# Casting weight loads, one PSUM ring of eight banks and a difference form of P*V in a fused RG-LRU and attention layer

## The edit

- The first load of each weight piece is one casting DMA on GpSimd's queue, float32 in HBM to bf16 in a ring slot; the staging buffers and all casts on ScalarE and VectorE are gone. The write to the scratch moves from GpSimd's to SyncE's queue (step `KS`).
- The ring has seven slots. A piece is loaded again only if it isn't among the most recent ones of the ring.
- All eight PSUM banks form one ring; scores take two tiles of it for each step.
- The transposed probabilities are used whole: the own part is no longer masked. The left part is, and it multiplies V(left) - V(own) in place of V(left); GpSimd makes this difference once a chunk.
- The factor 1/denominator is multiplied into the attention gate (step `SG`), so that one product reads the P*V tile where two steps followed each other.
- Convolutions and scans are done for two channel blocks at a time, interleaved.
- The last chunk, too, transposes probabilities and gated outputs by DMA.
- TensorE waits for h by tile of 128 tokens and for the merged tile by piece. The first four tiles of x are loaded into the buffers that hold the residual, which saves their second load.
- All order tables are new.

```diff
-NRING = 6
-NSTG = 6
+NRING = 7
+NBANK = 8

-XBAR = {"Ft": range(2, 8), "YT": range(2, 7), "T": range(2, 7)}
+XBAR = {"Ft": range(2, 8), "YT": range(2, 8), "T": range(2, 8)}

+    if ph == "S":
+        return [("s", ch, i, 0), ("s", ch, i, 1)]
...
-            ring[key] = (t, t % 6, t // 6)
+            ring[key] = (t, t % NBANK, t // NBANK)

     for ph, ch, i in order:
-        for p in pieces_of(ph, i):
-            if (ch, p) not in use_of:
-                use_of[ch, p] = len(uses)
+        ps = pieces_of(ph, i)
+        for p in ps:
+            recent = [u for u in range(max(0, len(uses) - NRING + len(ps) - 1), len(uses)) if uses[u] == p]
+            if recent:
+                u = recent[-1]
+            else:
+                u = len(uses)
                 uses.append(p)
                 last_tile.append(0)
-            last_tile[use_of[ch, p]] = ring[ring_tiles(ph, ch, i)[-1]][0]
+            use_of[ph, ch, i, p] = u
+            last_tile[u] = ring[ring_tiles(ph, ch, i)[-1]][0]

# SyncE
-                if u in convert:
-                    m = convert[u]
-                    for hf, done in ((0, "wca"), (1, "wcb")):
-                        k = (2 * m + hf) % NSTG
-                        if m >= NSTG // 2:
-                            e.wait_ge(S[done], m - NSTG // 2 + 1)
-                        e.dma_start(out=stage[k][:], in_=wP[uses[u], :, 4 * hf:4 * hf + 4, :].rearrange("p a b -> p (a b)")
-                                    ).then_inc(S["sg%d" % k], 16)
...
+            def keep_weights(k):
+                u = first_use[k]
+                s = u % NRING
+                e.wait_ge(S["wc%d" % s], 16 * nth[u])
+                e.dma_start(out=scr[uses[u]], in_=wring[s][:].rearrange("p a b -> p (a b)")).then_inc(S["kept%d" % uses[u]], 16)

# ScalarE
-                if ph == "C":
-                    k = 2 * i % NSTG
-                    e.wait_ge(S["sg%d" % k], 16 * (2 * i // NSTG + 1))
-                    wait_slot(e, first_use[i])
-                    e.activation(out=wring[first_use[i] % NRING][:, 0:4, :].rearrange("p a b -> p (a b)"), in_=stage[k][:],
-                                 func=AF.Identity).then_inc(S["wca"], 1)

# GpSimd
                 if ph == "C":
-                    p = pieces[i]
...
-                    e.wait_ge(S["wca"], i + 1)
-                    e.wait_ge(S["wcb"], i + 1)
-                    e.dma_start(out=scr[p], in_=wring[first_use[i] % NRING][:].rearrange("p a b -> p (a b)")).then_inc(S["kept%d" % p], 16)
+                    u = first_use[i]
+                    wait_slot(e, u)
+                    e.dma_start(out=wring[u % NRING][:].rearrange("p a b -> p (a b)"),
+                                in_=wP[uses[u]].rearrange("p a b -> p (a b)")).then_inc(S["wc%d" % (u % NRING)], 16)
...
+                    e.tensor_tensor(out=vdif[:], in0=vbuf[:, 0:4, :], in1=vbuf[:, 1:5, :], op=ALU.subtract).then_inc(S["vd"], 1)

# TensorE, P*V
-                                           rhs=vbuf[:, b + kb, c0:c0 + 64], start=(kb == 0), stop=(kb == 1))
+                                           rhs=(vbuf[:, b + 1, c0:c0 + 64] if kb else vdif[:, b, c0:c0 + 64]),
+                                           start=(kb == 0), stop=(kb == 1))

# VectorE
+                    whole = PT(U)[:, 8 + 4 * h:12 + 4 * h, :]
+                    left = PT(U)[:, 4 * h:4 * h + 4, :]
...
                     if xbar("T", ch):
                         wait_p(e, H)
-                        src = PT(U)[:, 8 + 4 * h:12 + 4 * h, :]
+                        e.tensor_tensor(out=left, in0=whole, in1=mask, op=ALU.mult).then_inc(S["pt"], 1)
...
-                    for kb in range(2):
-                        ins = e.tensor_tensor(out=PT(U)[:, 8 * kb + 4 * h:8 * kb + 4 * h + 4, :], in0=src,
-                                              in1=tri[:, kb:kb + 1, :].broadcast_to([128, 4, 128]), op=ALU.mult)
...
+                elif ph == "SG":
...
+                    e.scalar_tensor_tensor(out=gate, in0=gate, scalar=0.5,
+                                           in1=rden[U % 2][:].rearrange("p (a b) -> p a b", b=1).broadcast_to([128, 8, 64]),
+                                           op0=ALU.mult, op1=ALU.mult).then_inc(S["sgr"], 1)
                 elif ph == "PV":
...
-                    e.scalar_tensor_tensor(out=yg[U % 2][:], in0=yo[:], scalar=0.5, in1=sg[i % 4][:], op0=ALU.mult,
-                                           op1=ALU.mult).then_inc(S["yg"], 1)
+                    e.tensor_tensor(out=yg[U % 2][:], in0=bank(("PV", ch, i))[:], in1=sg[i % 4][:],
+                                    op=ALU.mult).then_inc(freed(("PV", ch, i)), 1)
```

More of the change, by code:

```diff
@@ new lines @@
+    PV1 Ft1+ Ft2+ AG3 T5 RG0 YT0 T6 RG1 YT1 Q4 T7 Q5 Q6 Q7 GA2 S8 S9 GA3 PV2 RX4 RX5 S10 RG2 RG3 YT2 S11 PV3 T8 T9 Ft3+ AG4 AG5
+    T10 T11 AG6 AG7 Q0+ Q1+ Q2+ Q3+ S12 S13 S14 ML0 ML1 T12 GA4 GA5 PV4 Q4+ Q5+ S15 RG4 T13 YT3 PV5 RG5 T14 RX6 RX7 AG0+ K0+ K1+
+    YT4 RX0+ RX1+ T15 GA6 GA7 S0+ S1+ Q6+ PV6 PV7 YT5 AG1+ AG2+ AG3+ YT6 T0+ Q7+ RG6 RG7 V0+ V1+ RX2+ YT7 GA0+ RG0+ GA1+ S2+ RG1+
+    T1+ RX3+ MO0 MO1 T2+ S3+ S4+ ML2 ML3 MO2 MO3 S5+ S6+ S7+ T3+ RX4+ RX5+ ML4 T4+ PV0+ PV1+ MO4 T5+ RG2+ YT0+ T6+ T7+ RG3+ ML5
@@ L102 @@
+    O5 O6 O7
 """.split()
 FIRST_SCALAR = """
[L105 to L108, removed]
@@ L121 @@
+    YT3 O0- YT4 O1- RG4 RG5 O2- O3- O4- RS2 S14 O5-
 """.split()
 LAST_SCALAR = """
[L124 to L127, removed]
+    Q0 O6-- CB6- CB7- O7-- S15- RX0 RX1 ML1- YT5- GA6- GA7- RS3- Q1 Q2 Q3 Q4 K0 K1 RG6- RG7- Q5 Q6 CB0 S0 Q7 CB1 RX2 RX3 S1 RG0
@@ L261, in build_program @@
     wring = [sb("wring%d" % i, [128, 8, 256], BF16) for i in range(NRING)]
-    stgx = [sb("stgx%d" % i, [128, 1024], F32) for i in range(2)]
     xt = [sb("xt%d" % i, [128, 1024], F32) for i in range(2)]
@@ L297, in build_program @@
     rden = [sb("rden%d" % i, [128, 8], F32) for i in range(2)]
-    BK = [nc.alloc_psum_tensor("bk%d" % i, [128, 512], F32) for i in range(6)]
-    SB = [nc.alloc_psum_tensor("sbk%d" % i, [128, 512], F32) for i in range(2)]
-    def xbuf(N):
-        return N if N < 4 else N % 2
+    BK = [nc.alloc_psum_tensor("bk%d" % i, [128, 512], F32) for i in range(NBANK)]
     def X(N):
-        return (xt + ot)[xbuf(N)]
+        return xres[N] if N < 4 else xt[N % 2]
     def P(H):
@@ L328, in build_program @@
             t = len(ring)
-            ring[key] = (t, t % 6, t // 6)
+            ring[key] = (t, t % NBANK, t // NBANK)
     uses, use_of, last_tile = [], {}, []
     for ph, ch, i in order:
-        for p in pieces_of(ph, i):
-            if (ch, p) not in use_of:
-                use_of[ch, p] = len(uses)
+        ps = pieces_of(ph, i)
[5 more added lines that the diff above has]
+                u = len(uses)
                 uses.append(p)
                 last_tile.append(0)
-            last_tile[use_of[ch, p]] = ring[ring_tiles(ph, ch, i)[-1]][0]
+            use_of[ph, ch, i, p] = u
+            last_tile[u] = ring[ring_tiles(ph, ch, i)[-1]][0]
     pieces = list(dict.fromkeys(uses))
     first_use = [uses.index(p) for p in pieces]
-    convert = {u: m for m, u in enumerate(first_use)}
-    loaded = {}
-    for u in range(len(uses)):
-        if u not in convert:
-            loaded[u] = sum(1 for v in loaded if v % NRING == u % NRING) + 1
-    stage = [stgx[0], stgx[1], xres[0], xres[1], xres[2], xres[3]]
+    reloads = [u for u in range(len(uses)) if u not in first_use]
+    nth = {}
+    for us in (first_use, reloads):
+        for u in us:
+            nth[u] = sum(1 for v in us if v <= u and v % NRING == u % NRING)
     def bank(key):
@@ L463, in _ @@
             for ph, ch, i in steps(nch, FIRST_SYNC, SYNC, LAST_SYNC):
-                if ph == "W" and issued < len(uses):
-                    load_weights(issued)
+                if ph == "W":
+                    if issued < len(reloads):
+                        load_weights(reloads[issued])
                     issued += 1
+                elif ph == "KS":
+                    keep_weights(i)
                 elif ph == "LX":
@@ L472, in _ @@
                     e.dma_start(out=gpost[:], in_=gbc[1]).then_inc(S["ld_gpost"], 16)
+                elif ph == "LD" and i == 3:
+                    e.dma_start(out=pv[:], in_=pvec).then_inc(S["ld_pv"], 16)
                 elif ph == "LD":
@@ L480, in _ @@
                     transpose_p(ch, i)
-                elif ph == "LR":
+                elif ph == "LR" and ch:
                     load_res(ch, i)
@@ L495, in weights, with wait_input @@
             def weights(ph, ch, i, j=0):
-                k = use_of[ch, pieces_of(ph, i)[j]]
-                if k in convert:
-                    e.wait_ge(S["wca"], convert[k] + 1)
-                    e.wait_ge(S["wcb"], convert[k] + 1)
-                else:
-                    e.wait_ge(S["ws%d" % (k % NRING)], 16 * loaded[k])
-                return wring[k % NRING]
+                k = use_of[ph, ch, i, pieces_of(ph, i)[j]]
```

(109 more changed lines are left out.)

237 lines of the change are left out of this document (108 added, 129 removed).

## The computation

```python
# x: (8, 4096, 1024) float32; per core one sequence of 4096 tokens
h = rms_norm(x, pre_norm_g)
proj = h @ w_in                                   # 1024 -> 6656
rnn_x, rnn_gate, q, k, v, attn_gate, merge_logits = split(proj)
c = causal_depthwise_conv(rnn_x, conv_w, conv_b)  # 4 taps
r = sigmoid(blockdiag(c, w_a) + b_a); i = sigmoid(blockdiag(c, w_x) + b_x)
a = exp(-8 * r * softplus(-lam)); u = sqrt(1 - a*a) * (i * c)
y_rnn = scan(h_t = a_t * h_(t-1) + u_t)
br_rnn = (y_rnn * silu(rnn_gate)) @ w_rnn_out
# 16 query heads, 4 kv heads, blocks of 128 queries against 256 keys, window 128, ALiBi, sinks
y_attn = sliding_window_sink_attention(q, k, v, sinks)
br_attn = (y_attn * silu(attn_gate)) @ w_attn_out
g_rnn, g_attn = split(sigmoid(merge_logits + b_gate))
out = (g_rnn * br_rnn + g_attn * br_attn) @ w_out
x = x + rms_norm(out, post_norm_g)
```

## Where the time went without the edit

| | |
|---|---|
| time, median of 3 runs | 1299.31 us (1295.16 to 1299.61) |
| profiled execution, slowest core (core 1), span | 1312.5 us |
| spans of cores 0 to 3 | 1307.4, 1312.5, 1291.3, 1286.2 us |
| spans of cores 4 to 7 | 1282.9, 1288.0, 1294.6, 1289.0 us |
| PE (TensorE) busy | 1234.1 us, 94% of the span |
| DVE (VectorE) busy | 1051.7 us, 80% |
| ACT (ScalarE) busy | 875.2 us, 67% |
| POOL (GpSimd) busy | 439.3 us, 33% |
| DMA | 275.47 MB, mean 210 GB/s |
| chain that ended last | PE 80%, DMA 6%, DVE 5%, issue 5%, ACT 2% |

### Profiler output for the unedited kernel

How to read it: one execution, slowest core, us unless ns; L and a number is a source line. 1 busy time by engine, 2 the same in 40 slices (tenths; PEclk the granted TensorE clock), 3 DMA queues, 4 the chain that set the end, 5 groups by cost and what they waited for, 6 DMA issues and landing times.

```text
span 1312.5 us, 32706 instructions; the slowest of 8 cores (1282.9 to 1312.5 us)
## 1 busy us (share of the span) xinstructions
PE 1234.1 (94%) x8032; PEld 670.9 (51%) x8032; DVE 1051.7 (80%) x2646; ACT 875.2 (67%) x2058; POOL 439.3 (33%) x615
## 2 busy tenths in 40 slices
PE   3887999998999999999999999999999999999997
PEld 2444454545554565447454565446454466455644
DVE  3679888689688978899689988889699888888823
ACT  5778866578577666768667676767667575657512
POOL 2224333245233323343234333334334231232321
PEclk9988888889999999999999999999999999999999
DMA  9998479888876797686986798675876875636264
GB/s 271 289 291 278 146 208 290 250 236 228 213 204 185 175 225 216 209 205 172 248 234 165 193 219 223 211 206 167 241 227 165 210 202 145 210 129 231 82 227 168
DMA packets 160214, 275.47 MB, mean 210 GB/s; under 512 B 98464, under 2 KB 98592, under 8 KB 160032
## 3 DMA queue, kind: packets, MB, share of 16 engines
q1 hardware_dynamic: 154272, 252.94, 68.2%
q0 software_dynamic: 5760, 20.45, 4.6%
HBM read 215.14 MB, written 36.70 MB: 192 GB/s over the span
## 4 chain that ended last, share of the span: by engine, by line
PE 80%; DMA 6%; DVE 5%; issue 5%; ACT 2%; POOL 1%; SPq 1%; DVEq 0%; ACTq 0%; POOLq 0%
PE bk L507 55%; PE bk L516 8%; PE bk L639 7%; PE sbk L571 3%; PE bk L600 2%; PE bk L544 2%; DMA PT<-probs 2%; DMA xt<-x 1%; DMA wring<-scr 1%; PE bk L555 1%; PE bk L557 1%; DMA xres<-wP 1%; DVE PT L955 1%; DMA hT<-hb 1%; PE bk L581 1%
## 5 line engine op out<-in xcount | busy, mean ns | idle before, releaser
L507 PE MATMUL bk<-hT,wring 128*128 128x512 bf16 x2688 | 627.2, 388 | 8.1 <-DMA wring<-scr 5.0
L507 PEld LDWEIGHTS bk<-hT,wring 128*128 128x128 bf16 x2688 | 259.0, 99 | 324.4 <-issue 75.5
L800 ACT ACTIVATE probs<-SC,nm 128x129 bf16<-128x129 f32 x512 | 205.6, 406 | 52.8 <-DVE rden L963 18.6
L870 DVE SCALAR_TENSOR_TENSOR cacc<-xr,pv,cacc 128x512 f32<-128x512 f32 x192 | 147.3, 771 | 13.8
L1080 POOL TENSOR_TENSOR mrg<-Mt 128x512 bf16<-128x512 f32 x64 | 88.0, 1376 | 187.8 <-DVE Mt L985 187.6
L937 DVE CUSTOM_DVE_ANT_0 SC<-sbk,dmask_sb,dc 128x128 f32<-128x128 f32 x512 | 149.1, 348 | 0.4
L816 ACT ACTIVATE Mt<-bk,dc 128x512 f32<-128x512 f32 x128 | 83.6, 682 | 97.0 <-POOL mrg L1080 49.1
L1053 POOL TENSOR_SCALAR cacc<-xr,pv 128x512 f32<-128x512 f32 x64 | 56.3, 880 | 218.6 <-DVE Wt L885 134.6
L516 PE MATMUL bk<-wring,hT 128*128 128x256 bf16 x1024 | 121.7, 277 | 5.6 <-ACT At L739 3.3
L507 PE MATMUL bk<-ygr,wring 128*128 128x512 bf16 x512 | 124.1, 386 | 1.8 <-DMA wring<-scr 1.8
L639 PE MATMUL bk<-wring,mrg 128*128 128x256 bf16 x1024 | 118.7, 275 | 7.1 <-POOL mrg L1080 2.6
(11 more groups left out here) (96 smaller groups left out, 1692.0 us busy)
## 6 DMA issues: line engine op xcount, KB each, us to landing
wring<-scr SPq DMA_DIRECT2D x266, 512.0 KB, 6.2
xres<-wP SPq DMA_DIRECT2D x50, 512.0 KB, 9.5
scr<-wring POOLq DMA_DIRECT2D x38, 512.0 KB, 9.0
xres<-x SPq DMA_DIRECT2D x32, 512.0 KB, 6.2
out<-xres SPq DMA_DIRECT2D x32, 512.0 KB, 5.2
xt<-x SPq DMA_DIRECT2D x30, 512.0 KB, 5.6
stgx<-wP SPq DMA_DIRECT2D x26, 512.0 KB, 11.2
PT<-probs SPq DMA_TRANSPOSE x80, 4.8
```

The source lines that it names most:

```text
L507: ins = e.matmul(bank(key)[:], lhsT=ws[:, d, j * 128:(j + 1) * 128], rhs=rhs[:, d, :], start=(d == 0), stop=(d == 7))
L800: e.activation(out=P(H)[:, k * w:k * w + 129], in_=SC[s][:, k, :], func=AF.Exp, scale=-1.0, bias=nm[s][:, k:k + 1], accum_out=den[U % 2][: ...
L870: ins = e.scalar_tensor_tensor(out=cacc[n % 2][:], in0=xr[n % 2][:, k:k + TC], scalar=pv[:, PV_CW + i * 4 + k:PV_CW + i * 4 + k + 1], in1= ...
```

## A guess before measuring

The prediction took TensorE to bound the kernel, with room at the start; 18 us there, 3 in the middle and 6 from the last chunk's transposes sum to 27 us, so 1299 becomes about 1273 us, range 1254 to 1300.

## Measured

The edit saved 2.2% of the run time.

The changed kernel takes 1269.05 us (median of 4 runs, 1267.69 to 1271.12) against 1298.88 us before (now the median of 4 runs). The ratio is 0.9782, with a 95% interval of 0.9764 to 0.9799, so it is 30 us faster; 1273 us were forecast.

A forecast was written before the change was run, and what follows sets the result against it.

The forecast's parts named there:

- 18 of 52 us of TensorE's idle time in the first 330 us: First 330 us: earlier loads of x, free engines and a looser order at the start win back 18 us.
- how long TensorE waited for casts directly: TensorE's waits for a cast were called short, such as 1.8 us.
- The largest wait, for the first normalized tiles of x: Start, before the first transposes: the 20.2 us wait stays in part, as x must come in, be squared and scaled.
- the middle (330 to 1150 us): TensorE busy 809.5 of 820 us, so 10 us at most to give back, whatever VectorE and ScalarE save.
- the ring and the seventh slot: Middle, 330 to 1150 us: shared PSUM ring and seventh weight slot give 3 of the 10 us.
- the last chunk's transposes take 8.6 us off TensorE: Last chunk: moving transposes to DMA takes 5.5 and 3.1 us off TensorE, 3 us given back, leaving 5.6 us.
- The way to a slower kernel that was named: First 100 us, at DMA limit: casting loads a third slower, some 25 us reach the end, 1320 us; slower 0.14.
- 18 + 3 + 6: Gains in us: start 18, middle 3, last chunk's transposes 6; sum 27 us.

## Looking back

### Why the prediction was right, and which of its terms were not

The prediction said 1273 us, faster; measured were 1269 us, ratio 0.9782. Its direction and its sum (27 us, against 30) held. Its terms did not hold one by one.

**Main cause.** Two things changed, and the time needs both. TensorE has less work of its own: on core 5 it is busy for 16.4 us less and idle for 7.1 us less, and the score matmuls (10.5 us) and the last chunk's transposes (8.3 us) account for that busy time and more. And the change takes work off VectorE and ScalarE (46.8 us less busy time on VectorE and 36.2 us on ScalarE, core 5), which in the new order tables is what keeps TensorE's waits short. That is shown by putting work back into the new kernel. With 38 casts of 128x1024 on each of the two engines it took 1288.8 us (ratio to before 0.9929, 19 us over the kernel after). With 96 mask products of 128x512 on VectorE in the last six chunks it took 1288.2 us (0.9912, 17 us over). With both it took 1308.7 us (1.0058): all of the 30 us was gone, and TensorE was idle for 101.8 us in place of 70.4. This last run overstates the part of the engine time somewhat, as VectorE was then 17.8 us busier than before the change. How much is owed to the new tables is argued from the old ones, not shown. In the old tables, casts cut to a sliver gave 0.5% (0.9947), while the ring of eight alone cost 3.0% and the last chunk's DMA transposes, their places in SyncE's order moved up, 2.2%.

**Forecast: 18 of 52 us of TensorE's idle time in the first 330 us come back.** The place was right, the size too large: idle time fell from 52.3 to 42.8 us, 9.5 us. With the casts back in the new kernel it was 53.0 us, so their time is worth about as much as all that came back. The prediction looked at how long TensorE waited for casts directly (1.8 us at the longest, 4.5 us in all on core 1), which says little. VectorE, with its casts among the rest, was busy for 92.8 of 100 us between 100 and 200 us, and 11.6 of TensorE's 14.8 us of idle time there were waits for masked tiles, scores and gates, all VectorE's work, though none of them for a cast. The largest wait, for the first normalized tiles of x, stayed as forecast: 16.3 us for 21.0.

**Forecast: the middle (330 to 1150 us) can give back 10 us at most, whatever VectorE and ScalarE save there, and the ring and the seventh slot give 3 of them.** This is the step that failed. TensorE's idle time in the middle did not fall by 3 us but rose from 10.5 to 16.1 us. And VectorE's time does matter there: with the mask products back, which by the profile added 30 us of VectorE's busy time, the idle time in the middle was 27.7 us. TensorE, busy for over 98% of this stretch, was taken for an engine that nothing else can slow. But its idle time was small only as long as the others kept pace: with the products back, its waits for PSUM banks that scores, merge gates and attention gates held grew from 9.8 to 20.2 us there. What made the middle's idle time rise from 10.5 to 16.1 us in the change itself was not tested; the largest of its waits are for the same banks.

**A term that was left out.** The score matmuls went from 53.9 to 43.4 us of TensorE's time, 10.5 us, with the same count. Each step has four matmuls on 64 rows, two on each half of the array; a step alone takes 0.33 us until the next work starts, three in a row 0.26 us each, that is 64 ns a matmul of 256 columns where one of 128 rows takes 116 ns (118.9 us for 1024). Nearly all steps stood alone before, few do after. The Trainium skill, "TensorE: Matmul & The Clock Gate", section "Why this matters for your kernels", says that matmuls with few rows in distinct row groups run at the same time. The trace agrees: 64 ns is well under the 116 ns of a matmul on all rows. What a row of steps saves over single ones is told by the rows alone. The ring alone did not do this: in the old tables the score matmuls stayed at 54.4 us. It takes the order that the ring allows.

**Forecast: the last chunk's transposes take 8.6 us off TensorE, 3 of which are given back.** They took 8.3 us off (5.7 and 2.6). In the new tables nothing was given back at the end: the idle time behind 1150 us fell from 14.6 to 11.5 us. In the old tables, with SyncE's places for them moved up, the same move cost 29 us: P*V waited up to 7.1 us for a tile that came through DMA, a weight reload came 6.5 us late, and the granted clock fell to 0.93 over 100 us around these waits. So the size was right by virtue of the tables, which the prediction had not weighed.

**The way to a slower kernel that was named** (casting loads a third slower than plain ones) did not come about. They ran at about 299 GB/s of their float32 bytes, the queue of the plain loads at 296 GB/s before. The Trainium skill, "DMA: Bandwidth & Descriptors", section "SWDGE vs HWDGE vs iDMA", ties a cast in a DMA to GpSimd's queue; the kernel does so, and no run here tried another. DMA time was not saved: the engines' share in the first 330 us is 0.85 before and 0.86 after.

By terms, on core 5: score matmuls 10.5, transposes 8.3, idle time at the start 9.5 and at the end 3.1, less 5.6 us in the middle, together 25.8 us; the span fell by 23.5 us. The difference is in TensorE's busy time, which fell by 16.4 us and not by 18.8 us. It goes with core 5's granted clock, 0.991 before and 0.986 after: on core 7, at 0.991 and 0.992, the same groups fell by 17.4 us and the busy time by 19.1 us. The forecast of 18 + 3 + 6 was near the total because 8.5 us too much at the start and 8.6 us too much in the middle stood against 10.5 us that were overlooked and nearly 6 us more at the end. That is luck: the largest saving of TensorE's own work was not in the sum, and the middle had the wrong sign. The mean span of cores 2 to 7 fell by 27.8 us; the rest to the measured 30 us lies in which core is slowest.

Left open: the work was put back in tables made without it. Tables made anew for the old work in the new form might do better, and none were tried. In the new kernel, neither scores on two banks of their own nor the last chunk's transposes back on TensorE were tried. Not tried alone in either kernel were the folded factor 1/denominator, the convolutions and scans in pairs and the seventh slot, nor the own mask taken away in the old tables.

### What to carry to other kernels

In a kernel whose engines follow fixed orders through shared buffers, a bound engine busy for 98% of the time does not make the others' time free: ask what they hold (here PSUM banks) and for how long, and test it by putting work back. Don't judge one part of such a change in the old order, where here one part gave 0.5% and two cost 2 to 3% while all together with new tables gave 2.2%. And the direct wait for an operation (4.5 us for all casts, where putting their time back cost 19 us) is no measure of its worth, as it leaves out all that stands behind the operation in its engine's order.

### What was not expected of the hardware

- The casting loads wrote 19.9 MB into on-chip memory and took 133 us of the 16 DMA engines, what 39.8 MB of float32 take at the rate of the plain loads' queue. So their time goes by source bytes here, and the GB/s column, which fell from 288 to 209 at the same busy share of 0.95, is no sign of a slower DMA.
- Score matmuls of 64 rows, two on each half of the array, cost 0.33 us per four when alone and 0.26 us when twelve follow each other.
- A wait can cost more than its length: after 6.5 us without work, TensorE took 5.52 us for 16 projections that take 3.63 us elsewhere.
- The 96 products put back were recorded with 58.8 us (613 ns each), but VectorE's busy time rose by only 30 us (1005.7 to 1035.3). Some 20 us of the difference are other instructions that were recorded shorter with the products between them (the convolution's, 804 ns for 869, and the product with 1/denominator, 798 ns for 948), the rest is overlap of records. Why they were shorter is open; the sum of a group is not what its removal gives back to the engine.
